# Seven-product down projections: another product order, and the input sums on VectorE

## What was changed

The seven products run in the order P1, P2, P5, P3, P6, P7, P4 (before: P1, P2, P5, P6, P3, P7, P4), each tile by tile, with the weight sums made in another order and place. The three sums of squared hidden blocks and their low parts go from GpSimd to VectorE, and the third group of a row of the hidden layer is rounded and subtracted one row later. The first layer's MLP now starts from h turned into rows, as the last layer's did. At its end the sums are copied back, and the squares of a row are summed by ScalarE's accumulation while it squares, placed on a diagonal and spread by TensorE. The last norm's steps stand in another order.

```diff
                     x12, x22, x11, x21 = range(s - 3, s + 1)
                     n = len(self.units)
-                    self.units += [(x11, 0), (x21, 0), (x11, sums + 1), (x11, sums + 3), (x22, 0), (x12, sums + 2),
+                    self.units += [(x11, 0), (x21, 0), (x12, sums + 1), (x22, 0), (x12, sums + 2), (x11, sums + 3),
                                    (x21, sums + 4)]
                     sums += 4
-                    for x in (x12, x22):
-                        self.release[x] = (self.w_lo_ready, n + 6)
-                    self.release[x11] = (self.w_sums, sums)
+                    self.release[x12] = (self.w_sums, sums)
+                    self.release[x22] = (self.w_lo_ready, n + 4)
+                    self.release[x11] = (self.w_lo_ready, n + 6)
                     self.release[x21] = (self.w_lo_ready, n + 7)
...
-    PRODUCTS = (("P1", 0, 4, 0, 0, 0), ("P2", 3, None, 1, 0, 0), ("P5", 4, 6, 2, 1, 1), ("P6", 5, 4, 3, 0, 1),
-                ("P3", 6, 6, 4, 0, 1), ("P7", 1, 4, 5, 1, 1), ("P4", 2, 4, 6, 1, 0))
-    KEPT = [p[0] for p in PRODUCTS if p[2]]
+    back = 0 if last else k.take_jobs(C)
+
+
+    PRODUCTS = (("P1", 0, 4, 0, 0), ("P2", 3, None, 0, 0), ("P5", 4, 6, 1, 1), ("P3", 6, 6, 0, 1),
+                ("P6", 5, 4, 0, 1), ("P7", 1, 4, 1, 1), ("P4", 2, 4, 1, 0))
+    NAMES = [p[0] for p in PRODUCTS]
+    KEPT, TAKEN = ["P1", "P5", "P3", "P6", "P7", "P4"], ["P1", "P5", "P6", "P7", "P3", "P4"]
     FORMER = {"P6": ("P1", 0), "P3": ("P5", 0), "P7": ("P6", 0), "P4": ("P7", 0), "P1": ("P4", 1), "P5": ("P3", 1)}
+    SAME_SUM = {"P1": ("P2", 1), "P5": ("P7", 1), "P6": ("P3", 1), "P3": ("P6", 0), "P7": ("P5", 0), "P4": ("P4", 1)}
     PARTS = (slice(1, 3), slice(3, 5), slice(5, 8))
-    SAME_SUM = {"P1": ("P2", 1), "P5": ("P7", 1), "P6": ("P3", 1), "P3": ("P6", 0), "P7": ("P5", 0), "P4": ("P4", 1)}
+    ROWS_DONE = ((2, 0), (3, 0), (0, 1), (1, 1), (2, 1), (3, 1), (0, 0), (1, 0))
...
-                for x, (name, part, bank, u, half, right) in enumerate(PRODUCTS):
-                    ws.wait(pe, WF + NS * q + 4 + u)
-                    outs = [k.bank(side[q] + m) if bank is None else k.ps[:, bank + m, :] for m in range(2)]
-                    by_row = name in ("P1", "P2")
-                    for j, m in [(j, m) for j in range(4) for m in range(2)] if by_row else \
-                            [(j, m) for m in range(2) for j in range(4)]:
-                        if j == 0:
-                            if bank is None:
-                                k.take(pe, side[q] + m)
-                            else:
-                                former, back = FORMER[name]
-                                if q >= back:
-                                    pe.wait_ge(k.s_ptaken, kept(former, q - back, m) + 1)
-                        if by_row and m == 0:
-                            pe.wait_ge(s_hlo, 2 * (y0 + 4 * q + j) + x + 1)
-                        if name == "P5" and m == 0:
-                            pe.wait_ge(s_hsum, 2 * (y0 + 4 * q + j) + 2)
-                        mm = mm3(pe, outs[m], [h[:, j, part, m * P:(m + 1) * P] for h in hid],
-                                 ws.wide_pair(WF + NS * q + 4 + u, j), j == 0 and name in ("P1", "P2", "P5"), j == 3,
-                                 bank is not None)
-                        if j == 3:
-                            mm.then_inc(k.done(side[q] + m) if bank is None else k.s_prod, 1)
+                for x, (name, part, bank, half, right) in enumerate(PRODUCTS):
+                    ws.wait(pe, WF + NS * q + 4 + x)
+                    if x < 3:
+                        pe.wait_ge(s_hlo, 3 * (y0 + 4 * q + 3) + x + 1)
+                    for m in range(2):
+                        if bank is None:
+                            out = k.bank(side[q] + m)
+                            k.take(pe, side[q] + m)
+                        else:
+                            out = k.ps[:, bank + m, :]
+                            former, ago = FORMER[name]
+                            if q >= ago:
+                                pe.wait_ge(k.s_ptaken, taken(former, q - ago, m))
+                        for j in range(4):
+                            mm = mm3(pe, out, [h[:, j, part, m * P:(m + 1) * P] for h in hid],
+                                     ws.wide_pair(WF + NS * q + 4 + x, j), j == 0 and name in ("P1", "P2", "P5"), j == 3,
+                                     bank is not None)
+                        mm.then_inc(k.done(side[q] + m) if bank is None else k.s_prod, 1)
...
-                    if last and q == 0:
+                    if q == 0:
...
-                squares[2].sum(pe)
+                    m.then_inc(k.done(back + n), 1)
+                    if c in (7, 1):
+                        for t in (2, 3) if c == 7 else (0, 1):
+                            pe.wait_ge(s_roots, (3, 4, 1, 2)[t])
+                            m = pe.matmul(k.ps[:, 7, t * P:(t + 1) * P], k.ones, diag[:, t, :], start=True, stop=True)
+                        if c == 1:
+                            m.then_inc(k.s_squares[2], 1)
...
+                    if a:
+                        higher(3 * y - 1)
+                    square(q, a, 0)
+                    higher(3 * y)
+                    ws.round(act, WF + NS * q + a + 2)
+                    square(q, a, 1)
+                    higher(3 * y + 1)
...
+            def input_sums(y):
+
+                dve.wait_ge(s_hsq, 2 * y + 2)
+                k.dve.link(dve, dve.tensor_tensor(tm[:, 5, :], tm[:, 0, :], tm[:, 3, :], ALU.add))
+                k.dve.link(dve, dve.tensor_tensor(tm[:, 6, :], tm[:, 5, :], tm[:, 1, :], ALU.subtract))
+                dve.tensor_tensor(tm[:, 7, :], tm[:, 4, :], tm[:, 6, :], ALU.subtract).then_inc(s_hcomb, 1)
...
+            def diagonal(t, squares):
+
+                dve.wait_ge(s_rows, squares)
+                k.dve.link(dve, dve.tensor_tensor(ost[:, t, 2:3], ost[:, t, 0:1], ost[:, t, 1:2], ALU.add))
+                dve.tensor_scalar(diag[:, t, :], k.ident, ost[:, t, 2:3], None, ALU.mult).then_inc(s_roots, 1)
...
-                    dve.wait_ge(s_hsq, 2 * y + 1)
-                    dve.tensor_tensor(tm[:, 2, :], tm[:, 1, :], tm[:, 0, :], ALU.subtract).then_inc(s_hd, 1)
-                    remainder(q, a, 0)
+                    if a:
+                        remainder(3 * y - 1)
+                    difference(y)
+                    remainder(3 * y)
+                    if a == 2:
+                        ws.combine(dve, U + 2, U + 2, U)
                     relu(q, a, 1)
                     ws.rest(dve, W + a + 2)
-                    remainder(q, a, 1)
-                    if a == 2:
-                        ws.combine(dve, U + 2, U + 5, U)
-                    elif a == 3:
-                        ws.combine(dve, U + 5, U + 4, U + 5)
-                for x in range(7):
-                    if last and q == 3 and x == 6:
-                        break
-                    late = x in (0, 1, 3)
-                    if not late:
-                        take(q, x)
-                    ws.rest(dve, U + x + 2)
-                    if x == 0:
-                        ws.combine(dve, U + 3, U + 4, U + 2)
-                    elif x == 2:
-                        ws.combine(dve, U + 6, U + 1, U + 3)
-                    if late:
-                        take(q, x)
-                    if last and q == 3 and x == 4:
-                        dve.wait_ge(s_out, 16)
-                        for t in (2, 3):
-                            mean(t, t + 1)
-                        for t in (2, 3):
-                            root(t, t + 3)
-                            scaled(t, 0)
-                            scaled(t, 1)
+                    remainder(3 * y + 1)
+                    input_sums(y)
+                take(q, "P1")
+                ws.rest(dve, U + 2)
+                remainder(3 * y + 2)
+                ws.combine(dve, U + 4, U + 3, U + 4)
+                ws.rest(dve, U + 3)
+                take(q, "P5")
+                ws.combine(dve, U + 5, U + 4, U + 5)
+                ws.rest(dve, U + 4)
+                ws.combine(dve, U + 6, U + 6, U + 4)
+                ws.rest(dve, U + 5)
+                take(q, "P6")
+                take(q, "P2")
+                ws.rest(dve, U + 6)
+                take(q, "P7")
+                take(q, "P3")
+                ws.rest(dve, U + 7)
+                if q < 3 or not last:
+                    take(q, "P4")
+                if q < 3:
+                    ws.rest(dve, U + 8)
...
+                mean(2, 5)
+                mean(3, 6)
+                take(3, "P4", (0,))
+                root(2, 7, 3)
+                root(3, 8, 4)
+                scaled(2, 0)
+                mean(0, 9)
+                take(3, "P4", (1,))
+                root(0, 10, 6)
+                scaled(0, 0)
+                mean(1, 11)
+                scaled(2, 1)
+                root(1, 12, 8)
+                scaled(1, 0)
```

(135 more changed lines are left out.)

62 lines of the change are left out of this document (27 added, 35 removed).

## What the kernel has to compute

```python
def rms_norm(x, g):
    xf = x.astype(jnp.float32)
    y = xf * lax.rsqrt(jnp.mean(jnp.square(xf), axis=-1, keepdims=True) + NORM_EPS)
    return (y * g.astype(jnp.float32)).astype(x.dtype)

def squared_relu_mlp(h, w_up, w_down):
    return jnp.square(jax.nn.relu(h @ w_up)) @ w_down

    for i in range(DEPTH):
        ...
        h = h + squared_relu_mlp(rms_norm(h, norm_ffn[i]), ffn_w_up[i], ffn_w_down[i])
    return rms_norm(h, norm_final)
```

## Where the time went without the edit

| what | before |
|---|---|
| time, median of 3 | 1947.73 us |
| the profiled execution, its time / its span | 1953.99 / 1952.2 us |
| TensorE busy | 1847.8 us (95%) |
| VectorE busy | 1297.7 us (66%) |
| ScalarE busy | 822.2 us (42%) |
| GpSimd busy | 382.6 us (20%) |
| mean granted TensorE clock | 0.978 |

### Profiler output for the unedited kernel

The page is one execution under the profiler, slowest core; times in us unless marked ns, Lnnn a source line. Parts: engine busy times, 40 slices in busy tenths (PEclk is TensorE's granted clock), DMA queues, the critical chain, the costliest instruction groups (busy, mean ns, idle before and its releaser), DMA issues.

```text
span 1952.2 us, 38841 instructions
## 1 busy us (share of the span) xinstructions
PE 1847.8 (95%) x16877; PEld 1511.0 (77%) x16877; DVE 1297.7 (66%) x1587; ACT 822.2 (42%) x1064; POOL 382.6 (20%) x257
## 2 busy tenths in 40 slices
PE   6999999999899999899999999999899999999996
PEld 5898658778687877685779998998787777878785
DVE  4897755445767667666748888887554357676766
ACT  4434664344333433323644443443643344433343
POOL 1000002012241505220003211111020023234150
PEclk8999999999999999899999999999999999999998
DMA  6226223213133131363442111112352130513321
GB/s 210 87 81 219 76 95 130 70 60 108 46 127 107 66 129 44 99 200 124 154 141 71 50 50 50 50 31 68 123 207 73 44 110 20 173 54 119 109 75 44
DMA packets 149843, 189.96 MB, mean 97 GB/s; under 512 B 11881, under 2 KB 119958, under 8 KB 148010
## 3 DMA queue, kind: packets, MB, share of 16 engines
q1 hardware_dynamic: 146352, 174.97, 27.8%
q0 software_dynamic: 3088, 12.45, 1.6%
q10 hardware_dynamic: 234, 0.06, 0.0%
HBM read 161.75 MB, written 21.51 MB: 94 GB/s over the span
## 4 chain that ended last, share of the span: by engine, by line
PE 46%; DVE 4%; ACT 3%; POOL 2%; issue 2%; DMA 0%; DVEq 0%; ACTq 0%
PE ps L407 9%; PE ps L409 9%; PE ps L408 9%; PE ps L2554 7%; ACT weights_split L353 2%; PE ps L2520 2%; PE ps L2567 1%; PE ps L2508 1%; POOL f_squared L1774 1%; PE ps L1888 1%; PE ps L1928 1%; POOL f_squared L1772 1%; DVE weights_split L371 1%; PE ps L2531 1%; PE ps L1387 1%
## 5 line engine op out<-in xcount | busy, mean ns | idle before, releaser
L371 DVE TENSOR_TENSOR weights_split<-w,weights_split 128x2048 fp32r<-128x2048 f32 x117 | 268.1, 2291 | 177.0 <-ACT weights_split L353 171.5
L353 ACT ACTIVATE weights_split<-w 128x2048 fp32r<-128x2048 f32 x118 | 225.9, 1914 | 258.0 <-PE ps L409 199.3
L407 PE MATMUL ps<-x_hn_hi,weights_split 128*128 128x512 f32 x640 | 252.5, 395 | 2.7 <-DVE f_squared L1655 2.7
L409 PE MATMUL ps<-x_hn_hi,weights_split 128*128 128x512 f32 x640 | 249.2, 389 | 0.0
L408 PE MATMUL ps<-x_hn_lo,weights_split 128*128 128x512 f32 x640 | 249.0, 389 | 0.0
L407 PE MATMUL ps<-weights_split,f_hidden_hi 128*128 128x512 f32 x448 | 185.2, 413 | 42.2 <-DVE weights_split L371 34.4
L408 PE MATMUL ps<-weights_split,f_hidden_hi 128*128 128x512 f32 x448 | 183.0, 409 | 0.0
L409 PE MATMUL ps<-weights_split,f_hidden_lo 128*128 128x512 f32 x448 | 182.2, 407 | 0.0
L1772 POOL TENSOR_TENSOR f_squared<-f_squared 128x256 f32<-128x256 f32 x32 | 74.4, 2325 | 404.1 <-ACT f_squared L1531 404.1
L1538 ACT ACTIVATE f_hidden_hi<-f_squared 128x512 fp32r<-128x512 f32 (+1 forms) x96 | 67.6, 704 | 191.9 <-POOL f_squared L1774 150.2
L407 PEld LDWEIGHTS ps<-weights_split,f_hidden_hi 128*128 128x128 f32 x448 | 89.6, 200 | 68.5 <-DVE weights_split L371 40.7
(11 more groups left out here) (388 smaller groups left out, 4024.2 us busy)
## 6 DMA issues: line engine op xcount, KB each, us to landing
w<-in_ffn_w_up_dram SPq DMA_DIRECT2D x24, 1024.0 KB, 7.0
w<-in_ffn_w_down_dram SPq DMA_DIRECT2D x24, 1024.0 KB, 6.3
w<-in_xattn_w_kv_dram SPq DMA_DIRECT2D x15, 1024.0 KB, 5.6
w<-in_ab_w_in_dram SPq DMA_DIRECT2D x10, 1024.0 KB, 5.0
w<-in_xattn_w_q_dram SPq DMA_DIRECT2D x8, 1024.0 KB, 5.1
w<-in_xattn_w_o_dram SPq DMA_DIRECT2D x8, 1024.0 KB, 5.1
f_weights<-in_ffn_w_up_dram SPq DMA_DIRECT2D x8, 1024.0 KB, 9.2
f_weights<-in_ffn_w_down_dram SPq DMA_DIRECT2D x8, 1024.0 KB, 5.3
```

Of the source, the lines that this page charges most:

```text
L353: act.activation(hi, raw, ACT.Copy).then_inc(k.w_hi_ready, 1)
L371: eng.tensor_tensor(lo, raw, hi.bitcast(F32), ALU.subtract).then_inc(k.w_lo_ready, 1)
L407: pe.matmul(out, lhs[0], rhs[0], start=start, stop=False, skip_group_check=shared)
L409: return pe.matmul(out, lhs[1], rhs[0], start=False, stop=stop, skip_group_check=shared)
```

## On the chip

The kernel now needs 2.7% less time.

The changed kernel takes 1893.59 us (median of four, 1892.64 to 1895.76) against 1947.37 us before (four runs, 1945.73 to 1948.1): a ratio of 0.9727, with a 95% interval of 0.971 to 0.9743. That is 53.8 us less.

What follows compares the result with a forecast made beforehand. The prediction took TensorE to bound the kernel, stopping once in each MLP quarter at P5. Its terms summed as 51 + 4 + 6 + 6 - 4 - 5 = 58 us less, so 1890 us, range 1876 to 1912 us.

Steps and rivals of the forecast that it cites:

- The stop at P5 and its clock: In each of eight MLP quarters, P5's 3.8 us wait and 2.6 us of low clock behind it go: 51 us less.
- The smaller stop at P2: In the MLP quarters, a smaller TensorE stop at P2 goes too: perhaps 4 us less.
- VectorE's load: About 36 us of VectorE work in a 38 us down projection causes small waits: 0.5 us a quarter, 4 us more.
- The end of the first layer: The 7.9 us hold by squares nearly goes, with some slow matmuls, against 32 more transposes of about 4 us: 6 us net.
- The very end: At the kernel's end the 5.3 us wait goes, with some clock; a longer VectorE tail costs 2 us: 6 us net less.
- The row squares ahead of P4's weights: In each last quarter, row squares stand ahead of rounding P4's weights: 2.5 us each, 5 us more in all.
- The strongest way to the other side: VectorE falls behind in every down projection, products wait a microsecond or more, clock stays low: 1960 us; slower by over 0.2%: 0.04.

## Looking back

### Why the prediction was right

**The main cause.** Before the change TensorE stopped once in each of the eight quarters for 3.7 to 3.8 us, at the product P5, and ran at a low clock afterwards. It does neither now: a middle quarter of 362 matmuls takes 82 us instead of 89 us. No single part of the change does this. From P5's first matmul in the second quarter of the first layer to the same in the third took:

| kernel | from, to (us) | us |
|---|---|---|
| before | 599.78, 688.83 | 89.05 |
| only P5's weights rounded earlier on ScalarE | 594.29, 680.55 | 86.26 |
| only the three sums and the third low parts moved to VectorE | 589.22, 673.72 | 84.50 |
| sums moved and P5's weights rounded earlier, old product order | 591.10, 675.55 | 84.45 |
| everything changed, but the sums kept on GpSimd | 593.39, 678.10 | 84.71 |
| the changed kernel | 588.52, 670.33 | 81.81 |

(In the second kernel the next quarter took 87.93 us; in each of the others it agrees within 0.2 us.) Moving the sums, with nothing else, took the kernel from 1948.75 to 1916.68 us. All the rest without the sums took it to 1911.84 us, which is 18 us above the changed kernel. The two parts overlap, 32 and 37 us alone and 54 us together, so their gains do not add up. Once the sums are moved and P5's weights are early, the new product order with its weight sums' places is worth another 2.6 us in a middle quarter: without it P6 and P3 wait 0.88 and 1.35 us.

**The stop at P5 and its clock, 51 us.** The prediction took 3.8 us of waiting and 2.6 us of low clock from each of eight quarters. Measured: the eight waits were 30.0 us. Behind them P5 took 8.0 to 8.5 us in the four quarters of the first layer and 7.2, 7.2, 8.0 and 7.9 us in the second, where it takes 5.55 us in the changed kernel; that is 18.6 us, so 48.6 us in all. The size was right. The reason given was that GpSimd is off the chain ahead of P5's weights, and that holds only in part. With ScalarE's order alone changed the stop at P5 fell from 3.76 to 0.91 us while GpSimd kept its sums, and came back at P6 (2.40 us); with everything but the sums changed it was 0.71 us, and the next P1 waited 1.76 us. And the prediction gave the product order no term of its own, though its 51 us rest on it: with the old order a stop stays one and two products later. It takes the pace, ScalarE's order and the product order together.

**The smaller stop at P2, 4 us.** P2's waits before were 1.74 us once and 0.45 us in six quarters, 4.4 us in all, as forecast; P1 had waited 2.5 us in the first quarter as well. All of these are gone.

**VectorE's load, 4 us against.** This step was mis-sized. It was forecast to be busy for about 36 of 38 us of a down projection and to cause small waits. It was busy 33.2 of 38.1 us in the third quarter of the first layer, and TensorE waited for nothing there. The work that moved is small on VectorE: a sum of 256 elements takes 0.42 us (GpSimd's three took 2.33, 1.07 and up to 2.67 us), and VectorE's own instructions became faster when GpSimd left: the first difference took 1.59 us in the median before and takes 0.42 us now, the second low part 1.23 us before and 0.69 us now. The moved work is 32 x (1.27 + 0.95) = 71 us on VectorE, and yet its busy time over the whole kernel grew by 15 us (1297.7 to 1313.0 us) when nothing but this was moved.

**The end of the first layer, 6 us net.** From the last addition to the next stage's first matmul it took 15.2 us before and 6.8 us now, 8.4 us less; 32 transposes came in, in the first quarter of this MLP (16 take 1.9 us in the trace of before, so 3.8 us). That is 4.6 us, near the 6 us forecast. No run isolated it. The forecast put at nothing what the turned rows do at the start of the first MLP: TensorE has a new wait of 2.7 us there, behind the first eight transposes.

**The very end, 6 us net.** TensorE waited 5.3 us ahead of the last product before. That product then took 8.5 us (1937.42 to 1945.94) and takes 7.3 us now, so the clock gave 1.2 us. From the end of the last addition to the end of the kernel it took 5.5 us before (1946.67 to 1952.2) and takes 7.9 us now (1882.95 to 1890.8), 2.4 us more, near the 2 us forecast. That is 5.3 + 1.2 - 2.4 = 4.1 us, ahead of the new wait, which the next term has.

**The row squares ahead of P4's weights, 5 us against.** Forecast as 2.5 us twice; measured as waits of 2.42 and 2.45 us. With the squares moved behind the rounding, the kernel took 1885.3 us, 8 us less. The clock behind the wait, which the forecast left out, is a part of it: the last product ran from 1874.9 to 1882.2 us, 7.3 us, where it takes 5.6 us with the squares moved. So 4.9 + 1.7 = 6.6 us are accounted for. In the first layer no low clock followed.

**A low clock at the start, not forecast.** Behind the wait for the first relu of each MLP the changed kernel shows a clock of 0.84 over 11 us, with 41 matmuls, in both layers. Before, the second layer had the same wait with 1.00 and 48 matmuls. That is 7 x 0.226 = 1.6 us a layer, 3 us in all. In the second layer the change does nothing at this place, and with the squares moved alone from the kernel before it showed 1.00, with the old product order 0.84; so there it is more likely chance than an effect. No run isolated it.

Together the measured terms are 48.6 + 6.9 + 4.6 + 4.1 - 4.9 - 3.2 = 56 us, where the changed stretches gave 55.7 us. (The new wait of 2.7 us lies mostly ahead of them.) The forecast of 58 us came that near because its errors had both signs. It allowed 4 us against VectorE that did not come and 3 us too little for the waits at P1 and P2; it had 1 to 2.5 us too much each at P5, at the end of the first layer and at the very end, and left out the low clock at the start. The strongest way to the other side, VectorE too slow for its new work, did not come, for VectorE's instructions were no longer held up by GpSimd's.

### What to carry to other kernels

Where a group of small elementwise steps lies between an accumulating engine and the next product, count them at what they take on the engine that is free at that moment, and take GpSimd's effect on VectorE with it: here 71 us of work moved to VectorE lengthened its busy time by only 15 us, as its other instructions were held up no longer.

A product that needs a derived operand belongs behind one that needs none. When only one link of a chain is freed (here ScalarE's order, or the sums), look at the next product: a stop stood there of 2.4 us with ScalarE's order alone, and of 1.05 us with the sums alone. And a stop of TensorE can be worth more than its length: here 3.7 to 3.8 us of waiting cost 5.3 to 6.7 us.

### What the runs showed of the hardware that was not expected

VectorE and GpSimd held each other up one instruction at a time. In the changed kernel with the sums back on GpSimd, the low part on GpSimd was recorded from 674.79 us while VectorE subtracted until 676.31 us. It ended at 678.00 us, 1.7 us after that, where it takes 1.85 us undisturbed. VectorE's next instruction was recorded from 676.51 us and ended at 680.15 us, 2.15 us after GpSimd's end, where it takes 2.29 us undisturbed. At half pace beside GpSimd until 678.00 us, VectorE's would have ended at 679.5 us. So each ended as if it had begun when the other had finished, give or take 0.15 us. The Trainium skill, in SBUF — State Buffer, section "Who interferes with whom", says that a VectorE instruction with two inputs in SBUF contends with a GpSimd instruction that reads SBUF, and that the pair of ports is held for a whole instruction; these two records agree with it.

How low the clock went behind a stop differed from stop to stop. These are windows of 11 us from the first matmul behind a stop; the number ahead of the DMA's two is the granted clock, a mean over the window of the two levels, 1.2 GHz (0.5) and 2.4 GHz (1.0). The kernel before, behind P5's 3.76 us in the second quarter of the first layer and in the second and third of the second layer:

```profile
599.78:610.78 11.00, 10.99 (x37) 8.84 (x38) 8.75 (x9) 3.83 (x2) 0.00 (x0) 0.74 0.00 0
1730.76:1741.76 11.00, 11.00 (x41) 8.93 (x42) 9.77 (x9) 3.84 (x2) 0.00 (x0) 0.84 0.01 1
1818.79:1829.79 11.00, 11.00 (x38) 8.87 (x39) 8.96 (x9) 3.84 (x2) 0.00 (x0) 0.77 0.01 2
```

The kernel with only ScalarE's order changed, behind two stops of 2.40 us at P6:

```profile
602.42:613.42 11.00, 11.00 (x48) 9.12 (x49) 10.03 (x9) 1.93 (x1) 0.00 (x0) 1.00 0.00 0
688.68:699.68 11.00, 10.99 (x41) 8.90 (x42) 8.39 (x7) 1.93 (x1) 0.00 (x0) 0.84 0.00 0
```

Of the eight stops at P5 six were followed by 0.72 to 0.77 and two by 0.84. Of the eight stops of 2.4 us in the other kernel four were followed by 1.00 and four by 0.84. With only the sums moved the stops at P5 and P6 were 0.5 to 1.4 us long, and the clock was 1.00 over 280 us of the first MLP. What made the difference between equal stops is not shown.
